# Decoder trunk on eight cores: another order of VectorE's and ScalarE's work between two blocks

## The chip, the cores and the metric

The kernel runs on the 8 cores of one Trainium2 chip. Each core computes 128 of the 1024 tokens from start to end, with the same program on its own data; the cores exchange nothing. The metric is the device time of one execution in microseconds (us), which is that of the slowest core.

## The reference, cut to what matters

The reference is a trunk of two layers, D = 1024, float32. Every layer is a mixer and a dense SwiGLU block, and each of these four blocks stands between two RMS norms:

```
for layer in range(DEPTH):
    a = rms_norm(h, g[0])
    y = attention heads @ w_out_even   (layer 0)   or   spatial_gating(a, ...)   (layer 1)
    h = h + rms_norm(y, g[1])
    f = swiglu(rms_norm(h, g[2]), w_ffn_in[layer], w_ffn_out[layer])
    h = h + rms_norm(f, g[3])
```

So there are three places at which a block's output `y` is normed, added to `h`, and the sum, with the next norm's gain, becomes the input of the next block's matrix products. The prediction calls them the first boundary (attention to the first SwiGLU), the second (first SwiGLU to spatial gating) and the third (spatial gating to the second SwiGLU). The kernel puts the scale 1/rms of the next norm behind the next product, so that the next input needs only `y`, its own scale and `h`.

## The kernel before

**Numbers and weights.** Each product is made of three bf16 matmuls: high half of the weights by high half of the input (L333), low by high (L334), high by low (L335). Weights come in groups of 128x2048 float32 (1 MB). SyncE loads a group into one of up to eight staging buffers `w_stage` (L279) as soon as the group that stood there before has been split. ScalarE copies the high half to bf16, `w_hi` (`his`, `split_hi`, L294), and VectorE subtracts it for the low half, `w_lo` (`los`, `split_lo`, L300). `his(act, n)` makes all high halves up to group n that are not made yet, `los(dve, n)` the low ones. `w_hi` and `w_lo` have eight slots in this part of the program, so a group can be split once TensorE is done with the group eight earlier. In the staging area, a group in the stretch around a boundary waits for the split of the group five or eight before it.

**Order of the work.** Every engine works through a list written by hand; nothing is scheduled. Each engine takes its instructions strictly in that order and waits at the one whose semaphore is missing.

**A boundary.** `boundary(b, ...)` stands once in ScalarE's list (from L1151) and once in VectorE's (from L1436), for b = 0, 1, 2, and for b = 3 in a short form at the end. ScalarE squares the two halves of `y` (`junk`, L1159), GpSimd makes the scale from the sums (`small`, L543, L534, L538), and then, quarter by quarter (four quarters of 256 columns):

- VectorE makes the quarter of the next input, `hg` (`next_in`, L1464), from `ygg` = y times gains. `y_gain(0)` has made the half of `ygg` for quarters 0 and 1, `y_gain(1)` (L1450) makes that for quarters 2 and 3.
- ScalarE makes the high half `hi_tok` of the quarter (`feat_hi`, L1118), VectorE the low half `lo_tok` (`feat_lo`, L1416).
- TensorE transposes both (`turn_feat`, L854) into one of two PSUM banks, and ScalarE copies the result to `featT` (`feat_copy`, L1122). Transposition i needs copy i-2 to be done.
- TensorE multiplies a quarter with the next block's weights, six matmuls a quarter in the first product. It runs transpositions 0 and 1, six matmuls of quarter 0, transposition 2, six of quarter 1, transposition 3, six of quarter 2, six of quarter 3. Before this it has run some spare matmuls (`keep_warm`, L940).

ScalarE's list, between the copies, also holds high halves of weights; `split` is the first group of them, and `after` the last group for which a slot is free. Before the quarters, the second and third boundaries have one of them more (`if b`). VectorE's list, behind the quarters, holds `los(dve, split + 3)`, then the update of `h` itself (`yg` L1478, `h` L1481), then more `los`. ScalarE squares the new `h` (L1175), GpSimd makes the next norm's scale of it (L534, L538), and the first use of this scale is `sg` (L1186, the gate) in a SwiGLU block and `v` (L1218, gelu) in the spatial gating block.

**After a boundary.** In the SwiGLU block VectorE makes the product `f` (L1491), further `los`, then the low half of `f` (`f_part`, L1498), and TensorE transposes that (L915) after two more of its products.

Of the kernel before, what the change touches and what calls it, by code (L numbers as in the profile page):

```python
# [19 lines left out]
QUARTERS = 4  # L20
# [108 lines left out]
class Chain:  # L129
# [10 lines left out]
    def link(self, eng, ins):  # L140
        self.note(ins)
        eng.wait_ge(self.sem, self.n)


class Core:
# [232 lines left out]
    def program(self):  # L378
# [14 lines left out]
        def quarter(buf, c):  # L393
            return buf[:, c * QW:(c + 1) * QW]
# [4 lines left out]
        with nc.Block() as block:  # L399
# [584 lines left out]
            def _(act):  # L984
# [135 lines left out]
                def feat_copy(s, i):  # L1120
                    act.wait_ge(q["feat_turned"], QUARTERS * s + i + 1)
                    act.activation(self.featT[:, FEAT_ORDER[s][i], :, :].rearrange("p k n -> p (k n)"),  # L1122
                                   self.bank_bf(4 + i % 2)[:, 0:4 * P], ACT.Copy).then_inc(q["feat_copied"], 1)
# [27 lines left out]
                def boundary(b, last_group, split=GROUPS):  # L1151

                    after = min(last_group + 1 + AHEAD, GROUPS)
                    for c in range(2):
                        if c:
                            act.wait_ge(self.w_used, last_group + 1)
                        else:
                            act.wait_ge(q["y_first"], b + 1)
                        act.activation(self.junk[:, c * HALF:(c + 1) * HALF], self.ps[:, OUT_BANK[b] + c, :], ACT.Square,  # L1159
                                       scale=ROOT_D, accum_out=self.stat(2 * b, 2 * c)).then_inc(q["y_squared"], 1)  # L1160
                    if b:
                        self.his(act, min(split + 1, after))
                    if b < 3:
                        for c in range(QUARTERS):
                            act.wait_ge(q["hg_done"], QUARTERS * b + c + 1)
                            feat_hi(b + 1, c, self.hg)
                            if c in (1, 2):
                                feat_copy(b + 1, c - 1)
                        self.his(act, min(split + 1, after))
                        for c in (2, 3):  # L1170
                            feat_copy(b + 1, c)
                            self.his(act, min(split + c, after))
                        self.his(act, min(split + 5, after))
                        act.wait_ge(q["h_done"], b + 1)
                        act.activation(self.junk[:, :], self.h[:, :], ACT.Square, scale=ROOT_D, accum_out=self.stat(2 * b + 1, 0)  # L1175
                                       ).then_inc(q["h_squared"], 1)
# [63 lines left out]
            def _(dve):  # L1240
# [195 lines left out]
                def boundary(b, last_group, split=GROUPS):  # L1436
# [3 lines left out]
                    after = min(last_group + 1 + AHEAD, GROUPS)  # L1440
# [22 lines left out]
                    def next_in(c):  # L1463
                        dve.scalar_tensor_tensor(out=quarter(self.hg, c), in0=quarter(self.ygg, c), scalar=r,  # L1464
                                                 in1=quarter(self.h_gain, c), op0=ALU.mult, op1=ALU.add
                                                 ).then_inc(q["hg_done"], 1)

                    next_in(0)
                    next_in(1)
                    link(dve, y_gain(1))  # L1470
                    for c in range(QUARTERS):
                        if c < 2:
                            next_in(2 + c)
                        feat_lo(b + 1, c, self.hg)
                    self.los(dve, min(split + 3, after))
                    for c in range(2):
                        part = slice(c * HALF, (c + 1) * HALF)
# [152 lines left out]
```

## Time and profile before

| | |
|---|---|
| three runs | 537.82, 540.4 and 581.98 us, median 540.4 us |
| profiled execution | 536.04 us |
| its span (slowest core, core 1) | 534.3 us, so 1.7 us lie around it |
| spans of the other cores | 525.5 to 531.2 us |
| TensorE, matmuls busy | 478.5 us, 90% of the span |
| VectorE busy | 440.9 us, 83% |
| ScalarE busy | 333.7 us, 62% |
| GpSimd busy | 130.4 us, 24% |
| weights and other loads | 120.88 MB read, 227 GB/s over the span |
| first, second and third boundary (first `hg`) | at 231.7, 341.5 and 431.0 us |

The span runs from the first to the last instruction of a core. Times in rows are microseconds from the span's start. Busy times of matmuls overlap, since they are pipelined: two that follow each other start closer than the duration that each shows. PE is TensorE's matmul part, PEld its weight load, DVE is VectorE, ACT ScalarE, POOL GpSimd, SPq SyncE's DMA queue.

### The profile page before, as it was taken

Reading aid. Unit: us, or ns where it says so; the run is one execution under the profiler, and the core shown is the slowest. Engines: PE = TensorE matmul, PEld = TensorE weight load, DVE = VectorE, ACT = ScalarE, POOL = GpSimd, SP = SyncE. Lnnn points to the kernel's source line nnn. Section 1 sums busy time; section 2 is a strip of 40 time slices with the busy share of each in tenths; the row PEclk is TensorE's granted clock in tenths of the full one; section 3 lists DMA queues with packets and bytes.
Section 4 is the critical chain, followed back from the end, with each engine's and each line's share of the span. In section 5 each row is a group of like instructions: output and inputs, shape, how many; then the busy total and the mean of one; then the engine's idle time right before and its main releaser. Section 6 shows DMA issues by size and latency. Waiting matters only on the chain.

```text
span 534.3 us, 7365 instructions; the slowest of 8 cores (525.5 to 534.3 us)
## 1 busy us (share of the span) xinstructions
PE 478.5 (90%) x2900; PEld 246.1 (46%) x2900; DVE 440.9 (83%) x505; ACT 333.7 (62%) x355; POOL 130.4 (24%) x90
## 2 busy tenths in 40 slices
PE   4999999997999789989699998698987888899995
PEld 2634555943445366554244433443453353444442
DVE  3954999968788898776869987788899978999993
ACT  4842562544553669866357866686856676887951
POOL 4700496571230369025100000111005012000000
PEclk9968999999698989989799999998998999999999
DMA  8999364020210205794988999977979999799941
GB/s 213 337 284 285 102 217 159 2 88 1 80 58 21 79 17 202 291 355 164 239 320 270 320 342 340 369 275 257 316 276 328 337 345 367 269 332 336 340 199 39
DMA packets 19793, 122.52 MB, mean 229 GB/s; under 512 B 2480, under 2 KB 3632, under 8 KB 6320
## 3 DMA queue, kind: packets, MB, share of 16 engines
q1 hardware_dynamic: 19456, 121.54, 67.5%
q10 hardware_dynamic: 304, 0.53, 0.4%
q8 instruction: 23, 0.38, 0.3%
q14 instruction: 10, 0.08, 0.1%
HBM read 120.88 MB, written 0.52 MB: 227 GB/s over the span
## 4 chain that ended last, share of the span: by engine, by line
PE 54%; DVE 23%; DMA 8%; ACT 7%; issue 3%; POOL 2%; SPq 1%; POOLq 0%; ACTq 0%; DVEq 0%
DVE w_lo L300 11%; PE ps L333 9%; PE ps L335 9%; PE ps L334 9%; DMA w_stage<-weights 6%; ACT w_hi L294 3%; PE ps L340 3%; PE ps L341 3%; PE ps L342 3%; DMA xT<-xT 2%; PE ps L675 2%; PE ps L774 2%; PE ps L747 2%; PE ps L655 2%; PE ps L651 2%
## 5 line engine op out<-in xcount | busy, mean ns | idle before, releaser
L300 DVE TENSOR_TENSOR w_lo<-w_stage,w_hi 128x2048 bf16<-128x2048 f32 (+1 forms) x91 | 210.3, 2346 | 21.0 <-ACT w_hi L294 20.8
L294 ACT ACTIVATE w_hi<-w_stage 128x2048 bf16<-128x2048 f32 (+1 forms) x101 | 187.4, 1891 | 16.4 <-DMA w_stage<-weights 16.4
L333 PE MATMUL ps<-w_hi,featT 128*128 128x512 bf16 x256 | 100.0, 390 | 5.3 <-DVE w_lo L300 3.6
L334 PE MATMUL ps<-w_lo,featT 128*128 128x512 bf16 x256 | 99.7, 389 | 0.0
L335 PE MATMUL ps<-w_hi,featT 128*128 128x512 bf16 x256 | 99.6, 389 | 0.0
L300 POOL TENSOR_TENSOR w_lo<-w_stage,w_hi 128x2048 bf16<-128x2048 f32 x12 | 49.0, 4087 | 27.2 <-ACT w_hi L294 27.0
L543 POOL TENSOR_SCALAR small<-small 128x1 f32<-128x1 f32 x4 | 4.7, 1165 | 188.7 <-ACT junk L1159 188.7
L333 PEld LDWEIGHTS ps<-w_hi,featT 128*128 128x128 bf16 x256 | 25.6, 100 | 36.2 <-DVE w_lo L300 4.9
L1302 DVE TENSOR_SCALAR_CACHE_REDUCE junk<-score,small 128x1024 bf16<-128x1024 f32 x31 | 39.6, 1278 | 1.0
L335 PEld LDWEIGHTS ps<-w_hi,featT 128*128 128x128 bf16 x256 | 25.6, 100 | 32.0 <-issue 3.4
L334 PEld LDWEIGHTS ps<-w_lo,featT 128*128 128x128 bf16 x256 | 25.6, 100 | 27.5 <-issue 2.2
L341 PE MATMUL ps<-xa,w_hi 128*128 128x128 bf16 (+1 forms) x128 | 35.5, 303 | 0.0
L340 PE MATMUL ps<-xa,w_hi 128*128 128x128 bf16 (+1 forms) x128 | 35.5, 303 | 0.0
L333 PE MATMUL ps<-w_hi,ffT 128*128 128x512 bf16 x88 | 33.5, 380 | 2.1 <-DVE w_lo L300 1.9
L342 PE MATMUL ps<-xa,w_lo 128*128 128x128 bf16 (+1 forms) x128 | 35.4, 302 | 0.0
L334 PE MATMUL ps<-w_lo,ffT 128*128 128x512 bf16 x88 | 33.4, 379 | 0.0
L335 PE MATMUL ps<-w_hi,ffT 128*128 128x512 bf16 x88 | 33.4, 379 | 0.0
L1076 ACT ACTIVATE aT<-ps 128x512 bf16<-128x512 f32 x32 | 18.5, 593 | 13.7 <-PE ps L774 13.5
L1370 DVE TENSOR_TENSOR aT<-ps,aT 128x512 bf16<-128x512 f32 x32 | 21.2, 686 | 6.9 <-ACT aT L1076 6.7
L1186 ACT ACTIVATE sg<-ps,small 128x256 f32<-128x256 f32 x22 | 10.4, 472 | 25.1 <-PE ps L335 22.6
L774 PE MATMUL ps<-ident,cum 128*128 128x128 f32 x96 | 16.5, 304 | 8.3 <-POOL cum L492 4.3
L589 PE MATMUL ps<-xT,w_idx 128*128 128x512 f32 x32 | 17.4, 672 | 7.2 <-DMA xT<-xT 7.2
(207 smaller groups left out, 900.3 us busy)
## 6 DMA issues: line engine op xcount, KB each, us to landing
w_stage<-weights SPq DMA_DIRECT2D x102, 1024.0 KB, 9.3
xT<-xT SPq DMA_DIRECT2D x8, 512.0 KB, 10.2
gain<-gains SPq DMA_DIRECT2D x7, 512.0 KB, 9.5
w_idx<-w_idx SPq DMA_DIRECT2D x8, 194.0 KB, 9.3
sw<-spatial_w SPq DMA_DIRECT2D x1, 1024.0 KB, 9.7
v_gain<-v_rows SPq DMA_DIRECT2D x1, 1024.0 KB, 11.3
v_bias<-v_rows SPq DMA_DIRECT2D x1, 1024.0 KB, 12.3
vis<-hidden SPq DMA_DIRECT2D x1, 512.0 KB, 19.9
```

The costliest lines, as they stand in the source:

```text
L294: eng.activation(hi, src, ACT.Copy).then_inc(self.hi_done, 1)
L300: eng.tensor_tensor(self.w_lo[SLOT_OF[g]][:, a:b], self.stage[STAGE_OF[g]][:, a:b], self.w_hi[SLOT_OF[g]][:, a:b], ALU.subtract).then_inc( ...
L333: pe.matmul(out, x_hi, hi, start=first, stop=False)
L334: pe.matmul(out, x_hi, lo, start=False, stop=False)
L335: return pe.matmul(out, x_lo, hi, start=False, stop=last)
L340: pe.matmul(out, hi, x_hi, start=first, stop=False)
L341: pe.matmul(out, hi, x_lo, start=False, stop=False)
L342: return pe.matmul(out, lo, x_hi, start=False, stop=last)
L774: ins = pe.transpose(self.ps[:, bank, j * P:(j + 1) * P], src[:, (4 * c + j) * P:(4 * c + j + 1) * P], self.ident[:, :])
L1076: act.activation(self.aT[n % 2][:, 0, c * HALF:(c + 1) * HALF], self.ps[:, turn_bank(n, c), :], ACT.Copy).then_inc(self.aT_hi[c], 1)
L1302: link(dve, dve.tensor_scalar(self.junk16[:, :], self.score[:, :], self.thr_f, None, ALU.is_ge, ALU.add, accum_out=self.count))
L1370: dve.tensor_tensor(self.aT[n % 2][:, 1, half], self.ps[:, turn_bank(n, c), :], self.aT[n % 2][:, 0, half], ALU.subtract).then_inc(self.aT ...
```

## The change

Two pieces of `boundary` are put in another order, in ScalarE's list and in VectorE's. No instruction is added or removed, none has another shape, and TensorE's, GpSimd's and SyncE's lists stay as they are.

```diff
@@ ScalarE, boundary(b) @@
                         for c in range(QUARTERS):
                             act.wait_ge(q["hg_done"], QUARTERS * b + c + 1)
                             feat_hi(b + 1, c, self.hg)
-                            if c in (1, 2):
-                                feat_copy(b + 1, c - 1)
-                        self.his(act, min(split + 1, after))
+                            if c == 1:
+                                feat_copy(b + 1, 0)
+                                feat_copy(b + 1, 1)
+                        self.his(act, min(split + 2, after))
                         for c in (2, 3):
                             feat_copy(b + 1, c)
-                            self.his(act, min(split + c, after))
+                        self.his(act, min(split + 3, after))
                         self.his(act, min(split + 5, after))
@@ VectorE, boundary(b) @@
                     next_in(0)
                     next_in(1)
+                    feat_lo(b + 1, 0, self.hg)
+                    feat_lo(b + 1, 1, self.hg)
                     link(dve, y_gain(1))
-                    for c in range(QUARTERS):
-                        if c < 2:
-                            next_in(2 + c)
-                        feat_lo(b + 1, c, self.hg)
+                    next_in(2)
+                    next_in(3)
+                    feat_lo(b + 1, 2, self.hg)
+                    feat_lo(b + 1, 3, self.hg)
                     self.los(dve, min(split + 3, after))
```

This is VectorE's list at the first boundary before; `ygg` is y times the gains, `hg` a quarter of the next input, `lo_tok` its low half.

```order
L1450 TENSOR_TENSOR ygg<-ps,gains_137 128x512 [waits y_squared,gains_ready]
L1464 SCALAR_TENSOR_TENSOR hg<-ygg,small,h_gain 128x256 [waits rstd_ready,dve_chain]
L1464 SCALAR_TENSOR_TENSOR hg<-ygg,small,h_gain 128x256
L1450 TENSOR_TENSOR ygg<-ps,gains_137 128x512 [waits y_squared]
L1464 SCALAR_TENSOR_TENSOR hg<-ygg,small,h_gain 128x256 [waits dve_chain]
L1416 TENSOR_TENSOR lo_tok<-hg,hi_tok 128x256 [waits feat_hi]
L1464 SCALAR_TENSOR_TENSOR hg<-ygg,small,h_gain 128x256
L1416 TENSOR_TENSOR lo_tok<-hg,hi_tok 128x256 [waits feat_hi] x3
```

And this is the same place after the change (its line numbers are one higher).

```order
L1451 TENSOR_TENSOR ygg<-ps,gains_137 128x512 [waits y_squared,gains_ready]
L1465 SCALAR_TENSOR_TENSOR hg<-ygg,small,h_gain 128x256 [waits rstd_ready,dve_chain]
L1465 SCALAR_TENSOR_TENSOR hg<-ygg,small,h_gain 128x256
L1417 TENSOR_TENSOR lo_tok<-hg,hi_tok 128x256 [waits feat_hi] x2
L1451 TENSOR_TENSOR ygg<-ps,gains_137 128x512 [waits y_squared]
L1465 SCALAR_TENSOR_TENSOR hg<-ygg,small,h_gain 128x256 [waits dve_chain]
L1465 SCALAR_TENSOR_TENSOR hg<-ygg,small,h_gain 128x256
L1417 TENSOR_TENSOR lo_tok<-hg,hi_tok 128x256 [waits feat_hi] x2
```

The low halves of quarters 0 and 1 moved ahead of the second `ygg`, which stood ahead of both before; those of quarters 2 and 3 follow both of their `hg`.

ScalarE's list at the first boundary before, from the third quarter's high half on; `featT` is the copy of a transposed quarter, `w_hi` the high half of a group of weights.

```order
L1122 ACTIVATE featT<-ps 128x512 [waits feat_turned]
L1118 ACTIVATE hi_tok<-hg 128x256 [waits hg_done]
L1122 ACTIVATE featT<-ps 128x512 [waits feat_turned]
L1118 ACTIVATE hi_tok<-hg 128x256 [waits hg_done]
L294 ACTIVATE w_hi_69<-w_stage_63 128x2048 [waits w_used,w_landed3]
L1122 ACTIVATE featT<-ps 128x512 [waits feat_turned]
L294 ACTIVATE w_hi_70<-w_stage_60 128x2048 [waits w_used,w_landed0]
L1122 ACTIVATE featT<-ps 128x512 [waits feat_turned]
```

The same place after the change.

```order
L1122 ACTIVATE featT<-ps 128x512 [waits feat_turned] x2
L1118 ACTIVATE hi_tok<-hg 128x256 [waits hg_done] x2
L294 ACTIVATE w_hi_69<-w_stage_63 128x2048 [waits w_used,w_landed3]
L294 ACTIVATE w_hi_70<-w_stage_60 128x2048 [waits w_used,w_landed0]
L1122 ACTIVATE featT<-ps 128x512 [waits feat_turned] x2
```

Both weight halves now stand ahead of the third and fourth copy. At the second and third boundary one weight half, which stood between these two copies, moved ahead of both:

```order
-L1122 ACTIVATE featT<-ps 128x512 [waits feat_turned]
-L1118 ACTIVATE hi_tok<-hg 128x256 [waits hg_done]
-L1122 ACTIVATE featT<-ps 128x512 [waits feat_turned]
-L1118 ACTIVATE hi_tok<-hg 128x256 [waits hg_done]
-L1122 ACTIVATE featT<-ps 128x512 [waits feat_turned]
+L1122 ACTIVATE featT<-ps 128x512 [waits feat_turned] x2
+L1118 ACTIVATE hi_tok<-hg 128x256 [waits hg_done] x2
 L294 ACTIVATE w_hi_71<-w_stage_63 128x2048 [waits w_used,w_landed3]
-L1122 ACTIVATE featT<-ps 128x512 [waits feat_turned]
+L1122 ACTIVATE featT<-ps 128x512 [waits feat_turned] x2
 L294 ACTIVATE w_hi_68<-w_stage_60 128x2048 [waits w_used,w_landed0]
```

This is ScalarE at the second boundary; the weight half `w_hi_68` and the two that follow it stand behind all copies, as before.

## Rows read from the trace of the kernel before

**Rows 1.** The page's DMA share in 40 slices, its chain that ended last, and core 1's clock.

```profile
DMA  8999364020210205794988999977979999799941
...
PE 54%; DVE 23%; DMA 8%; ACT 7%; issue 3%; POOL 2%; SPq 1%; POOLq 0%; ACTq 0%; DVEq 0%
...
core 1: 534.3 us, clock 0.951
```

**Rows 2.** Chain in order of time, core 1: start, length, what.

```profile
236.31 1.81 ACT w_hi L294
238.14 4.58 DVE w_lo L300 x2
...
345.61 0.43 PE ps L334
...
436.79 1.91 ACT w_hi L294
```

**Rows 3.** Timeline of the first boundary: start, length, engine, line, operation [idle before it].

```profile
231.71 0.88 DVE L1464 SCALAR_TENSOR_TENSOR hg<-ygg,small,h_gain 128x256 f32<-128x256 f32 x2 [0.64 <-POOL small L538]
232.23 0.81 ACT L1118 ACTIVATE hi_tok<-hg 128x256 bf16<-128x256 f32 x2 [2.59 <-DVE hg L1464]
232.51 0.68 DVE L1450 TENSOR_TENSOR ygg<-ps,gains 128x512 f32<-128x512 f32 x1
...
233.63 0.42 DVE L1416 TENSOR_TENSOR lo_tok<-hg,hi_tok 128x256 bf16<-128x256 f32 x1
...
234.20 0.27 PE L854 MATMUL ps<-ident_bf,hi_tok 128*128 128x128 bf16 x2 [2.16 <-DVE lo_tok L1416]
...
234.62 0.60 ACT L1122 ACTIVATE featT<-ps 128x512 bf16<-128x512 bf16 x1 [1.57 <-PE ps L854]
...
235.27 0.39 PE L333 MATMUL ps<-w_hi,featT 128*128 128x512 bf16 x1
...
236.20 1.91 ACT L294 ACTIVATE w_hi<-w_stage 128x2048 bf16<-128x2048 f32 x1
...
240.28 0.60 ACT L1122 ACTIVATE featT<-ps 128x512 bf16<-128x512 bf16 x1
...
242.64 1.40 DVE L1478 SCALAR_TENSOR_TENSOR yg<-ps,small,gain 128x512 f32<-128x512 f32 x2
```

**Rows 4.** Timeline, TensorE, behind the first boundary: the first transposition in the SwiGLU block.

```profile
258.63 0.61 PE L915 MATMUL ps<-ident_bf,f_part 128*128 128x128 bf16 x4 [5.52 <-DVE f_part L1498]
```

**Rows 5.** Timeline of the second boundary and of the first use of its scale.

```profile
345.10 0.51 PE L333 MATMUL ps<-w_hi,featT 128*128 128x512 bf16 x1
...
348.21 0.60 ACT L1122 ACTIVATE featT<-ps 128x512 bf16<-128x512 bf16 x1 [2.07 <-PE ps L854]
...
348.70 1.90 ACT L294 ACTIVATE w_hi<-w_stage 128x2048 bf16<-128x2048 f32 x1
...
351.14 0.10 PEld L333 LDWEIGHTS ps<-w_hi,featT 128*128 128x128 bf16 x1 [0.35 <-ACT featT L1122]
...
355.13 1.40 DVE L1478 SCALAR_TENSOR_TENSOR yg<-ps,small,gain 128x512 f32<-128x512 f32 x2
...
362.65 1.27 ACT L1218 ACTIVATE v<-ps,small 128x512 f32<-128x512 f32 x2 [2.37 <-POOL small L538]
```

**Rows 6.** Timeline of the third boundary.

```profile
434.57 0.39 PE L333 MATMUL ps<-w_hi,featT 128*128 128x512 bf16 x1
...
435.88 0.28 PE L854 MATMUL ps<-ident_bf,hi_tok 128*128 128x128 bf16 x2
...
439.23 0.10 PEld L333 LDWEIGHTS ps<-w_hi,featT 128*128 128x128 bf16 x1 [0.65 <-ACT featT L1122]
...
443.23 1.40 DVE L1478 SCALAR_TENSOR_TENSOR yg<-ps,small,gain 128x512 f32<-128x512 f32 x2
```

**Rows 7.** DMA issues of the stretch 226 to 228 us: count, KB, median us to landing.

```profile
w_stage<-weights SPq DMA_DIRECT2D x2, 1024.0 KB, 9.1
```

**Rows 8.** Core 1 over a stretch: busy times, granted clock, DMA share, GB/s.

```profile
235.30:246.00 10.70, 10.70 (x48) 4.90 (x49) 7.97 (x7) 6.25 (x8) 0.00 (x0) 0.84 0.88 350
```

## The prediction

> **What bounds the kernel now.** I read the busy times first, with TensorE at 90% of the span. But the chain that ended last lies on it for 54% only, 23% lie on VectorE and 7% on ScalarE [rows 1]. The reader is to see that the whole is not one engine's stretch, so each boundary has to be asked which engine ends last there. The chain in order of time answers it: at the first boundary it goes from a high half of weights to two low halves and on to `yg`, at the third again through a high half [rows 2]. So what decides behind a boundary is not when TensorE starts but when VectorE comes to `yg` and `h`, from which the next scale is made. The timeline behind the boundaries confirms it: TensorE idles 5.52 us for `f_part` behind the first [rows 4], and the gelu behind the second waits 2.37 us for GpSimd's scale [rows 5].
>
> Then I laid out the first boundary from its rows [rows 3]. Before the first matmul TensorE waits 2.16 us for the first `lo_tok`. Its high half is done at 232.23 + 0.41 = 232.64 (half of the pair's 0.81), but VectorE has put `ygg` (0.68) and a third `hg` (0.48) in between, so `lo_tok` starts at 233.63.
>
> **The change part by part.** Nothing is added or removed; both edits move work. I count from the first boundary's rows and carry the differences to the others, whose quarters have the same steps.
>
> *VectorE's edit.* The first `lo_tok` can start 0.03 after its high half, at 232.67 instead of 233.63: 0.96 earlier. The first transposition, the first copy and the first matmul (235.27) come 0.96 earlier with it: 234.31. `ygg` moves from 232.51 to 233.41, behind two `lo_tok` (starts 0.34 to 0.40 apart), so the last two `hg` end at 234.61 and 235.01.
>
> *ScalarE's first edit* (copies 0 and 1 in a row, then the last two high halves). Copy 0 starts at 234.62 - 0.96 = 233.66, copy 1 at 234.15, the high halves at 234.65 and 235.05, just behind their `hg`, and ScalarE is free for weights at 235.36 instead of 236.20: 0.84 earlier. The last `lo_tok` also comes 0.84 earlier. I take this 0.84 for all three boundaries.
>
> *ScalarE's second edit* differs by boundary.
>
> First boundary: both weight halves (1.91 each, starts 1.81 apart) go ahead of the last two copies. They run 235.36 to 237.27 and 237.17 to 239.08. VectorE follows with the low halves, 4.58 for the two [rows 2]: 237.30 to 239.59 and 239.51 to 241.80. `yg` starts at 241.78 instead of 242.64: **-0.86**. TensorE pays: its six matmuls and a transposition, twice, take 1.31 + 0.22 each at full clock (434.57 to 435.88 in [rows 6]), so it has used quarters 0 and 1 at 237.37, and copy 2 ends at 239.58. That is a new idle stretch of 2.3 us. The fourth copy now ends at about 240.1 (240.88 before), so TensorE starts on the last quarter at 239.63 + 1.31 = 240.94, when before it could not start before 240.88. Its net is nothing here, and what lies behind it hides even a loss: the 5.52 us of idle [rows 4]. Bounds: 0 if `yg` is held elsewhere, -0.86 if all of it goes through. I take -0.86, as the chain's own pieces lie on this path.
>
> The second weight half there must have landed by 237.17 (238.48 before). The two loads issued between 226 and 228 landed after 9.1 [rows 7], so between 235.1 and 237.1: just in time.
>
> Second boundary: the weight half that waited behind copy 2 (idle of 2.07 before that copy, then the half at 348.70 [rows 5]) fills that idle instead, at 345.19 to 347.09. Copy 3 no longer stands behind it. On TensorE the matmuls run here at half clock for a while, 0.43 a matmul [rows 2]; if that lasts to 348.6 as now, with the first matmul at 345.10 - 0.96 = 344.14, quarters 0 and 1 and the fourth transposition end at 348.9, copy 3 at 349.5, the next weight half at 351.4, its low half (2.29) at 353.7. `yg` starts at 353.65 instead of 355.13: **-1.5**. At full clock the same sum gives 352.4, -2.75. If only TensorE's part counted it would be -0.97 (last quarter at 350.17, not 351.14). I take -1.5, because half clock is what the rows show.
>
> Third boundary: the weight half moves from 436.79 [rows 2] to 434.67, ending at 436.57. The first matmul comes at 433.61, quarters 0 and 1 and the transpositions end at 436.65. Copy 2 ends at 437.07 (a new idle of 0.45 on TensorE), copy 3 at 437.57; the next weight half ends at 439.37, its low half at 441.85, so `yg` starts at 441.8 instead of 443.23: **-1.45**. TensorE alone would gain 0.84 (last quarter at 438.40, not 439.23 [rows 6]). I take -1.45, since the chain passes this half; bounds -0.84 and -1.45.
>
> **A rule against the row.** VectorE's instructions start 0.08 before the one ahead ends: two `hg` of 0.48 take 0.88 [rows 3]. The Trainium skill, VectorE: DVE Perf Modes, section "The DRAIN you can't avoid", says that after every operation the next waits until the pipe is empty, which would cost each moved instruction its full length. By that reading the third `hg` would come some 0.24 later than I have it, and each boundary would win about 0.6 instead of 0.84, in all 0.7 less. The row decides for the overlap.
>
> **The sum.** 0.86 + 1.5 + 1.45 = 3.8 us. Against the profiled execution: 536.04 - 3.8 = 532.2. That execution lies 0.8% below the median of the runs, 540.4. Of the four executions shown 581.98 stands far off and 536.04, 537.82 and 540.4 lie together; I take their middle as the kernel's usual time: 537.82 - 3.8 = **534.0 us**, 0.7% faster. What a measurement of this kernel can tell from no change is about 2%, so this counts as no change.
>
> **The rivals.**
>
> *The gain is absorbed* (18%). Only what TensorE gets directly counts, because something else ends last where I follow `yg` (loads, above all at the first boundary: if the second half's load lands after 237.17, ScalarE stands still, and the third copy, the low half and `yg` stand behind it). For it: the page's DMA share stands at nine tenths or near it in most slices behind the first boundary [rows 1], and [rows 7] leave 0.1 us in the worse case. Against it: the idle of [rows 4] is ended by VectorE, not by a load. Time: 0 + 0.97 + 0.84 = 1.8 less, 536.0 us; none at all is 537.8.
>
> *TensorE's clock turns for the better* (10%). This core was granted 0.951 [rows 1]; shorter idle ahead of the first matmul could spare the half clock of the second boundary. Then -2.75 counts there, and TensorE's part of the first and second gets 1.7 each (eight matmuls at 0.43 instead of 0.22), of which one lies on a path that decides. Time: 537.8 - 0.86 - 2.75 - 1.45 - 1.7 = 531.0 us.
>
> *The new idle stretches cost clock, slower than before* (10%). Place: the 2.3 us hole that copy 2 leaves at the first boundary and the 0.45 at the third, in front of products that keep TensorE busy without a pause. Price: a stretch at half clock takes 0.43 a matmul instead of 0.22 [rows 2]; the one at the second boundary, eight matmuls long, costs 1.7. It decides from the third such stretch more, where TensorE is the bound: 3 x 1.7 - 3.8 = 1.3, so 539.1 us, with five 542.5 us. For it: the granted clock is 0.84 over the stretch behind the first matmul of this boundary [rows 8], where the idle ahead was only 2.16 [rows 3], and the hole is as long. Against it: behind the first boundary 5.52 us of slack take up three of them.
>
> The Trainium skill, TensorE: Matmul & The Clock Gate, Part 1, has it that the halved clock is the default state and that activity lifts it, so it speaks for this rival and against putting weights ahead of copies. By it one could expect one more stretch at half clock behind the hole, 1.7 on TensorE, within the slack.
>
> *The change doesn't do what it says* (part of the absorbed case): if the transpositions, not `lo_tok`, set copy 0, nothing moves ahead of it. The 2.16 us that `lo_tok` ended speak against it.
>
> **How the numbers follow.** My forecast has 62%: its own range is 532 to 537, from 2.5 to 5.1 gained and 2 us of difference between executions. With the absorbed case (18%), better clock (10%) and worse clock (10%) the range is 529.0 to 541.0: 537.82 - 5.1 - 3.1 below, where no core lags as core 1 does here (the next is at 531.2, not 534.3), and 539.1 with an execution like that of 540.4 above. Faster by over 2% (under 529.6 against 540.4) takes the best of the clock case and a low execution, 4%; slower by over 2% needs over 551, 2%; within 2% is 94%.
>
> **What would show it.** In the profile of the changed kernel, counted from each boundary's first `hg`: first `lo_tok` at 0.96 (1.92 before), first matmul at 2.6 (3.56), first weight half at 3.65 (4.49 at the first boundary). At the first boundary copy 3 ahead of `h` follows copy 2 directly, TensorE idles about 2.3 us for copy 2, and `yg` comes at 10.07 (10.93). At the second, no wait for copy 3 and `yg` at 12.1 (13.59); at the third `yg` at 10.8 (12.22) with an idle of 0.45 for copy 2. The wait for `f_part` behind the first boundary stays near 5. Wrong would be: `yg` as late as before at two of the boundaries, a wait of ScalarE for a load in front of the last two copies, or a granted clock under 0.94 on most cores.

## The result and the profile after

| | before | changed |
|---|---|---|
| timed runs, median | 539.22 us (4) | 533.08 us (4: 533.82, 533.78, 531.95, 532.38) |
| ratio to the kernel before | | 0.9885, 95% interval 0.9839 to 0.993 |
| the change timed again, with the experiments | 537.23 us (35) | 532.25 us (12), ratio 0.9922, interval 0.989 to 0.9954 |
| span of the profiled execution | 534.3 us | 532.1 us |

Some executions of this program, of either kernel, come out up to 10% longer, with the cores of one half of the chip at a lower granted clock; the ratios leave those out, and the high ends of the runs are of this kind.

The second pair has more executions and the narrower interval: 0.8% of 537.23 is 4.2 us. The forecast was 3.8 us less, 534.0 us. Both ratios lie within 2% of no change, as forecast.

The timeline of the first boundary after the change, on core 3, the slowest, answers to [rows 3]. VectorE's line numbers are one to three higher than before.

```profile
232.86 0.88 DVE L1465 SCALAR_TENSOR_TENSOR hg<-ygg,small,h_gain 128x256 f32<-128x256 f32 x2 [0.64 <-POOL small L538]
...
233.83 0.82 DVE L1417 TENSOR_TENSOR lo_tok<-hg,hi_tok 128x256 bf16<-128x256 f32 x2
234.40 0.27 PE L854 MATMUL ps<-ident_bf,hi_tok 128*128 128x128 bf16 x2 [1.22 <-DVE lo_tok L1417]
...
235.28 0.88 DVE L1465 SCALAR_TENSOR_TENSOR hg<-ygg,small,h_gain 128x256 f32<-128x256 f32 x2
...
235.47 0.39 PE L333 MATMUL ps<-w_hi,featT 128*128 128x512 bf16 x1 [0.37 <-ACT featT L1122]
...
236.52 3.70 ACT L294 ACTIVATE w_hi<-w_stage 128x2048 bf16<-128x2048 f32 x2
...
238.45 4.49 DVE L300 TENSOR_TENSOR w_lo<-w_stage,w_hi 128x2048 bf16<-128x2048 f32 x2 [1.38 <-ACT w_hi L294]
240.12 1.06 ACT L1122 ACTIVATE featT<-ps 128x512 bf16<-128x512 bf16 x2
...
240.75 0.39 PE L333 MATMUL ps<-w_hi,featT 128*128 128x512 bf16 x1 [2.07 <-ACT featT L1122]
...
242.86 1.40 DVE L1481 SCALAR_TENSOR_TENSOR yg<-ps,small,gain 128x512 f32<-128x512 f32 x2
```

Count from the first `hg` at 232.86. The first `lo_tok` starts at 0.97 (forecast 0.96), the first matmul at 2.61 (2.6), the first weight half at 3.66 (3.65), `yg` at 10.00 (10.07). The wait of TensorE for the first `lo_tok` went from 2.16 to 1.22, and the new idle for copy 2 is 2.07 (2.3). The two weight halves run without a pause on this core, so the second load had landed in time.

The timelines of the other two boundaries on the same core, which answer to [rows 5] and [rows 6]:

```profile
342.53 0.88 DVE L1465 SCALAR_TENSOR_TENSOR hg<-ygg,small,h_gain 128x256 f32<-128x256 f32 x2 [0.61 <-POOL small L538]
...
346.19 1.90 ACT L294 ACTIVATE w_hi<-w_stage 128x2048 bf16<-128x2048 f32 x1
...
349.89 0.60 ACT L1122 ACTIVATE featT<-ps 128x512 bf16<-128x512 bf16 x1 [0.94 <-PE ps L854]
350.38 5.50 ACT L294 ACTIVATE w_hi<-w_stage 128x2048 bf16<-128x2048 f32 x3
...
354.53 1.40 DVE L1481 SCALAR_TENSOR_TENSOR yg<-ps,small,gain 128x512 f32<-128x512 f32 x2
...
430.25 0.88 DVE L1465 SCALAR_TENSOR_TENSOR hg<-ygg,small,h_gain 128x256 f32<-128x256 f32 x2 [1.30 <-POOL small L538]
...
433.92 1.89 ACT L294 ACTIVATE w_hi<-w_stage 128x2048 bf16<-128x2048 f32 x1
...
436.35 0.39 PE L333 MATMUL ps<-w_hi,featT 128*128 128x512 bf16 x1 [0.27 <-ACT featT L1122]
...
440.99 1.41 DVE L1481 SCALAR_TENSOR_TENSOR yg<-ps,small,gain 128x512 f32<-128x512 f32 x2
```

At the second boundary `yg` stands at 12.00 (forecast 12.1), and the wait in front of the weights is now ScalarE's own 0.94 for the fourth transposition, which half clock makes late. On core 4, whose clock did not fall there, `yg` came at 10.74, as the forecast had it for full clock (10.84). At the third it stands at 10.74 (10.8), and the new idle of TensorE is 0.27 (0.45).

The chain in order of time of the changed kernel shows the path that the forecast followed, from the first boundary into the SwiGLU block:

```profile
236.52 1.91 ACT w_hi L294
...
238.45 4.49 DVE w_lo L300 x2
242.94 1.33 DVE yg L1481 x2
...
244.30 1.24 DVE h L1484
...
248.02 0.48 ACT sg L1187
248.50 1.81 ACT w_hi L294
...
250.33 8.13 DVE w_lo L300 x2
258.46 0.35 DVE f_part L1501
...
258.86 0.60 PE ps L915 x4
```

The reader is to see that no matmul of the first product is in it between `yg` and the transposition at 258.86. TensorE idled 4.98 us for that one on this core and on three others, and 3.3 us on the other four; before it was 5.52 on core 1 [rows 4] and 5.5 to 5.9 on all.

Now the time itself. I cut each core's span at the first `hg` of each boundary; the windows view shows the three stretches, first before (core 1), then after (core 3):

```profile
231.71:341.54 109.83, 98.23 (x487) 45.91 (x486) 88.31 (x75) 71.16 (x67) 12.01 (x8) 0.95 0.88 295
341.54:431.01 89.47, 77.31 (x387) 37.97 (x388) 79.17 (x70) 61.44 (x55) 12.41 (x9) 0.94 0.89 307
431.01:534.30 103.29, 91.82 (x467) 42.66 (x465) 89.70 (x80) 70.69 (x68) 4.53 (x5) 0.99 0.79 276
```

```profile
232.86:342.53 109.67, 96.46 (x487) 45.18 (x486) 88.20 (x76) 71.11 (x67) 12.01 (x8) 0.97 0.94 300
342.53:430.25 87.72, 76.94 (x387) 37.88 (x388) 79.11 (x70) 61.91 (x55) 12.42 (x9) 0.94 0.93 306
430.25:532.10 101.85, 91.74 (x467) 42.68 (x465) 89.65 (x80) 70.95 (x68) 4.53 (x5) 0.99 0.82 284
```

The first number behind the colon-separated bounds is the length. One core is a poor witness in the first stretch, where the clock differs between cores, so the table below gives means over the eight cores of one profiled execution each, from the starts of `hg` and `yg` in each core's timeline. "y1" to "y3" is `yg` behind the first `hg`, "s1" to "s3" the stretch from the first boundary to the second, to the third, and to the end.

```
                               y1     y2     y3       s1      s2      s3
before                      11.09  13.70  12.21   109.32   89.29  103.31
changed                     10.00  12.07  10.74   108.65   87.54  101.85
changed, again              10.00  12.04  10.74   108.30   87.08  101.82
VectorE's edit only         10.48  12.39  11.27   109.34   87.32  102.35
ScalarE's edits only        11.01  13.47  11.78   109.35   88.19  102.86
weights back                10.08  12.06  11.27   108.18*  87.98  102.38
TensorE late                10.00  11.93  10.74   106.99   88.30  102.56
VectorE late                12.51  14.38  13.25   111.20   89.64  104.34
hole filled                 10.00  12.16  10.73   108.82*  87.43* 101.86*
h first                      7.80   6.37   6.33   105.51   84.69  100.73
h first, again               7.80   6.35   6.33   105.66   84.67  100.73
h first, hole filled         7.80   6.40   6.33   106.49   85.47  100.72
h first, no hole             7.80   6.38   6.33   107.47   85.09  100.78
h first, wait filled         7.80   6.40   6.33   105.31   85.27  100.68
```

(*Six cores. With the weights back, two whose granted clock was 0.92 and 0.91 are left out of s1; with the hole filled, two whose clock was 0.93 are left out of the whole row.) The cores of one execution scatter by 0.4 to 1.5 us (standard deviation) around s1 and s2, and by about 0.1 around s3. So s3 resolves a tenth of a microsecond and s1 hardly a half. Before and after differ by 0.7 to 1.0, 1.8 to 2.2 and 1.5 us, 3.9 to 4.7 in all.

The first stretch can be cut once more, at the first transposition of `f_part` (L915). The next table gives its start behind the first `hg`, what is left of s1 behind it, and the time that the clock records show at half clock (the lower of TensorE's two levels, 0.5 of the full clock) from 12 us behind the first `hg` to the second boundary, again as means over the cores.

```
                            f_part   rest of s1   half clock
before                       27.09      82.23        5.6
changed                      25.99      82.66        4.7
changed, again               26.00      82.30        4.7
VectorE's edit only          26.47      82.87        6.8
ScalarE's edits only         27.00      82.35        6.8
TensorE late                 26.00      81.00        1.3
VectorE late                 28.51      82.69        8.7
hole filled (six cores)      25.99      82.83        6.8
h first                      24.58      80.93        1.8
h first, again               24.58      81.07        2.1
h first, hole filled         24.58      81.91        3.4
h first, no hole             24.58      82.89        6.0
h first, wait filled         24.98      80.34        0.1
```

Two things stand in it. In every kernel without `h` first the transposition starts 15.98 to 16.01 behind `yg`, on each core: VectorE sets that place. And the rest goes with the half clock in it: over the cores of all fourteen profiles (without the two slowed ones of the weights back) it is 80.3 us with under 1 us of half clock (23 cores), 81.9 with 3 to 4 us (32 cores) and 82.8 with 6 to 8 us (51 cores), each with a scatter of 0.7 to 0.8. Four cores with 10 us have 82.5; there a part of it lies inside the longer wait.

### The profile page after: what moved, and what is told of

Read it like the earlier page. It is cut to its first block, busy times and chain, and to the rows that moved or that the text cites. A ratio compares the mean times of both kernels' runs of the same rounds, so it can differ in the third digit from the quotient of the medians.

```text
span 532.1 us, 7365 instructions; the slowest of 8 cores (522.3 to 532.1 us)
## 1 busy us (share of the span) xinstructions
PE 476.7 (90%) x2900; PEld 245.9 (46%) x2900; DVE 440.1 (83%) x505; ACT 334.8 (63%) x355; POOL 133.7 (25%) x90
## 4 chain that ended last, share of the span: by engine, by line
PE 48%; DVE 25%; DMA 9%; ACT 9%; issue 4%; POOL 3%; SPq 1%; POOLq 0%; ACTq 0%; DVEq 0%
DVE w_lo L300 12%; PE ps L333 8%; PE ps L335 8%; PE ps L334 8%; DMA w_stage<-weights 6%; ACT w_hi L294 4%; DVE cum L1363 3%; DMA xT<-xT 3%; PE ps L675 2%; PE ps L774 2%; PE ps L608 2%; PE ps L651 2%; PE ps L655 2%; PE ps L653 2%; PE ps L747 2%
## 5 line engine op out<-in xcount | busy, mean ns | idle before, releaser
L1069 ACT ACTIVATE cum<-soft 128x1024 f32<-128x1024 f32 x8 | 8.5, 1058 | 23.4 <-DVE soft L1364 23.4
```

## The experiments

My theory (A) was that `yg` and `h` on VectorE decide behind each boundary, the rival (B) that TensorE's earlier first matmul does, and a second rival that loads take up what the first boundary gives.

**The change again**, as the yardstick of the next three kernels.

> The change once more, as the yardstick for the next three kernels on the same chip. Theory A (the chain over yg on VectorE sets the gain) and theory B (TensorE's earlier first matmul sets it) both expect what its first profile shows: yg at 10.0, about 12.0 and 10.74 us behind the first hg of the three boundaries, and 4 to 6 us less than the kernel before.

Measured: 532.25 us, 0.9922 (0.989 to 0.9954), 4.2 us less. The three `yg` as expected.

**VectorE's edit only.** ScalarE's list is the old one:

```diff
-                            if c == 1:
-                                feat_copy(b + 1, 0)
-                                feat_copy(b + 1, 1)
-                        self.his(act, min(split + 2, after))
+                            if c in (1, 2):
+                                feat_copy(b + 1, c - 1)
+                        self.his(act, min(split + 1, after))
```

(with the second `his` back in the loop over copies 2 and 3, as before).

> VectorE's new order with ScalarE's old list. The first matmul comes 0.96 earlier at each boundary (2.6 us behind the first hg). On ScalarE the third high half must wait for its hg, so the first weight half at the first boundary comes at about 4.1 instead of 4.49. Theory A: yg comes 0.4 earlier at the first boundary, 1.0 at the second and 1.0 at the third, so the stretches from boundary to boundary and to the end shrink by just these, together 2.4 us less than before. Theory B: each stretch shrinks by 0.96 wherever yg is, together 2.9.

Measured: 534.21 us, 0.9964 (0.9929 to 1.0). The first matmul came at 2.62. `yg` came 0.61, 1.31 and 0.94 earlier; s3 shrank by 0.96, which both theories allow, s2 by 1.97, and s1 not at all: the transposition of `f_part` came 0.62 earlier, and the rest of s1, with more half clock in it, took 0.64 longer. This kernel can't tell A from B. Its interval overlaps with that of the whole change; that VectorE's edit alone is worth less shows at the third boundary, where s3 is 0.5 longer than with the whole.

**ScalarE's edits only.** VectorE's list is the old one:

```diff
-                    feat_lo(b + 1, 0, self.hg)
-                    feat_lo(b + 1, 1, self.hg)
                     link(dve, y_gain(1))
-                    next_in(2)
-                    next_in(3)
-                    feat_lo(b + 1, 2, self.hg)
-                    feat_lo(b + 1, 3, self.hg)
+                    for c in range(QUARTERS):
+                        if c < 2:
+                            next_in(2 + c)
+                        feat_lo(b + 1, c, self.hg)
```

> ScalarE's new order with VectorE's old list. The first matmul stays at 3.56 us behind the first hg. Theory A: yg at about 11.05 at the first boundary (0.1 later than before), 13.0 at the second (0.6 earlier), 11.75 at the third (0.5 earlier), together 1.0 us less than before. Theory B: nothing changes, as the first matmul doesn't move.

Measured: 537.22 us, 0.9995 (0.9969 to 1.002). The third boundary, on core 0:

```profile
429.50 0.88 DVE L1465 SCALAR_TENSOR_TENSOR hg<-ygg,small,h_gain 128x256 f32<-128x256 f32 x2 [1.30 <-POOL small L538]
...
441.28 1.40 DVE L1479 SCALAR_TENSOR_TENSOR yg<-ps,small,gain 128x512 f32<-128x512 f32 x2
```

`yg` stands at 11.78 (expected 11.75), 0.43 earlier than before, and s3 shrank by 0.45 with the first matmul where it was (3.56). That speaks for A at the third boundary. `yg` at the second came at 13.47, not 13.0, since the fourth transposition, which comes late at half clock, held up ScalarE there (1.81 us on core 3, where `yg` came at 14.0). The whole is within the interval of no change.

**Weights back.** The change, but the weight half stands behind the third copy again:

```diff
-                        self.his(act, min(split + 2, after))
+                        self.his(act, min(split + 1, after))
                         for c in (2, 3):
                             feat_copy(b + 1, c)
-                        self.his(act, min(split + 3, after))
+                            self.his(act, min(split + c, after))
```

> VectorE's new order and ScalarE's first edit (copies 0 and 1 in a row), but the weight half back behind the third copy. Theory A: yg at 10.1 at the first boundary (10.0 with the whole change), about 12.1 at the second (12.0), 11.15 at the third (10.74), so 0.5 us slower than the whole change, most of it behind the third boundary; TensorE's idle of 2.07 ahead of the third quarter at the first boundary is gone, and nothing is won by that. Theory B and the theory that the hole at the first boundary costs: the kernel is as fast as the whole change or up to 2 us faster.

Measured: 535.37 us, 0.9947 (0.9922 to 0.9972). All three `yg` came within 0.12 of the expected places, and s3 is 0.53 to 0.56 longer than with the whole change, as `yg` there is 0.53 later. s1 is the same within its scatter, without TensorE's hole; half clock behind the wait for `f_part` is 6.2 us on these six cores. So of the change's 1.47 at the third boundary, ScalarE's weights ahead of both copies are worth 0.53; at the first they are worth nothing that can be seen.

**TensorE late.** Twenty spare matmuls in front of the third quarter of each boundary's first product; their results are not used.

```diff
+                        if n == 0 and k == 4:
+                            keep_warm(20)
                         hi, lo = feat_chunk(s, k, FEAT_ORDER[s])
```

> The change, with 20 spare matmuls (4.7 us) on TensorE ahead of the third quarter of the first product at each boundary; their results are not used. At the first boundary 2.1 of them fill the idle stretch, so TensorE is 2.6 late; at the others about 4.5. Theory A: behind the first boundary 5 us of idle for f_part take it all up, the stretch to the second boundary grows by under 0.3; behind the second and third about 3 us of idle for weights and f_part take a part, and these stretches grow by 1.5 to 2.5 each. Theory B: the three stretches grow by 2.6, 4.5 and 4.5. If the hole cost clock at the first boundary, the first stretch would even shrink.

Measured: 536.54 us, 0.9916 (0.9871 to 0.996), the ratio of the change itself. On core 5:

```profile
230.11 4.68 PE L942 MATMUL ps<-ident,ones 128*128 128x128 f32 x40
...
250.44 0.40 PE L917 MATMUL ps<-ident_bf,f_part 128*128 128x128 bf16 x4 [2.70 <-DVE f_part L1503]
```

The 4.68 us of spare work sit at every boundary, and TensorE still waits 2.70 for `f_part`. s1 did not grow but shrank by 1.3 to 1.7, s2 grew by 0.8 to 1.2 and s3 by 0.7, each less than expected. B falls: of 4.7 us more on TensorE at most 1.2 come through at a boundary, so 0.96 less at its start cannot be what the change won. That the sum stays is owed in part to the clock: at the first boundary the place of `f_part` is unchanged (26.00), and what shortened s1 lies behind it, where half clock fell from 4.7 to 1.3 us.

**VectorE late.** Two operations more in front of `yg`; what they write is overwritten.

```diff
                     self.los(dve, min(split + 3, after))
+                    for _ in range(2):
+                        link(dve, dve.tensor_tensor(self.yg[:, :], self.hg[:, :], self.h[:, :], ALU.add))
```

> The change, with two more operations of 1.22 us on VectorE ahead of yg at each boundary, whose results are overwritten. Theory A: yg comes 2.4 later and all of it goes through, so each of the three stretches (first to second boundary, second to third, third to the end) grows by 2.2 to 2.6, the whole by 7. Theory that loads take up what the first boundary gives: the first stretch grows by under 1, the others by 2.4. Theory B: under 1 everywhere, since TensorE's first matmul is where it was.

Measured: 544.48 us, 1.0059 (1.0009 to 1.011) of the kernel before, 7.4 us above the change by the two ratios and 7.1 to 8.0 by the stretches. The third boundary on core 4:

```profile
435.35 2.48 DVE L1480 TENSOR_TENSOR yg<-hg,h 128x1024 f32<-128x1024 f32 x2
437.86 1.41 DVE L1483 SCALAR_TENSOR_TENSOR yg<-ps,small,gain 128x512 f32<-128x512 f32 x2
```

The 2.5 us went through at all three boundaries: s1 grew by 2.6 to 2.9, s2 by 2.1 to 2.6, s3 by 2.5. A holds, and the rival in which loads take up what the first boundary gives falls: there the delay goes through in full.

**h first.** If VectorE's way to `h` decides, it should be shortened. `yg` and `h` go ahead of all low halves but one, and ScalarE squares `h` ahead of its last two weight halves:

```diff
                         self.his(act, min(split + 3, after))
-                        self.his(act, min(split + 5, after))
                         act.wait_ge(q["h_done"], b + 1)
...
+                        self.his(act, min(split + 5, after))
...
-                    self.los(dve, min(split + 3, after))
+                    self.los(dve, min(split + 1, after))
...
+                    self.los(dve, min(split + 3, after))
                     self.los(dve, min(split + 4, after))
```

> The change, with yg and h on VectorE ahead of all but the first low half of weights, and the square of h on ScalarE ahead of the last two weight halves. yg comes at about 7.8, 6.5 and 6.5 us behind the first hg (10.0, 12.0 and 10.74 now). Theory A: behind each boundary TensorE's idle shrinks, by 2.2 of its 5 at the first, by up to its 2.6 at the second, by 1 to 1.5 at the third, so 4 to 6 us less than the change in all. Theory B, or if the low halves that come later are missed or their staging buffers come free late: no gain, or up to 3 us slower.

Measured: 529.09 us, 0.977 (0.9697 to 0.9843). `yg` came at 7.80, 6.37 and 6.33. s1 shrank by 2.8 to 3.1, s2 by 2.4 to 2.9, s3 by 1.1, 6.3 to 7.1 in all against the change, more than expected. The first use of the second boundary's scale, with the change on core 3 and then with h first on core 5:

```profile
362.05 1.27 ACT L1219 ACTIVATE v<-ps,small 128x512 f32<-128x512 f32 x2 [2.37 <-POOL small L538]
...
367.57 0.39 PE L333 MATMUL ps<-w_hi,featT 128*128 128x512 bf16 x1 [2.18 <-DVE w_lo L300]
```

```profile
340.12 0.88 DVE L1465 SCALAR_TENSOR_TENSOR hg<-ygg,small,h_gain 128x256 f32<-128x256 f32 x2 [0.61 <-POOL small L538]
...
346.59 1.40 DVE L1481 SCALAR_TENSOR_TENSOR yg<-ps,small,gain 128x512 f32<-128x512 f32 x2
...
355.46 1.26 ACT L1219 ACTIVATE v<-ps,small 128x512 f32<-128x512 f32 x2
```

With the change `v` comes 19.52 behind the first `hg` and waits for the scale; with h first it comes at 15.34, and no wait for the scale stands there. Not all of what `yg` won arrives. At the first boundary `yg` came 2.2 us earlier and `f_part` 1.4; the other half of what s1 won is less half clock behind it (1.8 us for 4.7). At the second `yg` won 5.7 us and s2 2.4 to 2.9, at the third 4.41 and only 1.1: there A ends, and something else is the bound. It was not traced.

> The version with h first once more, as the yardstick for the other three and because its six executions so far leave a wide interval. Theory A expects 0.977 to 0.985 of the kernel before, and stretches of about 105.5, 84.7 and 100.7 us.

Measured again: 528.18 us, 0.9793 (0.9741 to 0.9846), with the same stretches within 0.2.

**Hole filled.** The shrinking of s1 with TensorE late asked for a reason. My guess (D) was that the hole at the first boundary costs clock.

```diff
+                        if s == 1 and n == 0 and k == 4:
+                            keep_warm(9)
                         hi, lo = feat_chunk(s, k, FEAT_ORDER[s])
```

> The change, with 9 spare matmuls (2.1 us) in TensorE's idle stretch ahead of the third quarter at the first boundary only; their results are not used. Theory D, formed from the kernel with late TensorE: the idle stretch costs clock, and filled with matmuls it leaves fewer stretches at half clock at 234 to 243 and 248 to 260 us, so the way from the first to the second boundary shrinks by 1 to 1.5 (108.3 to 108.7 with the change) and the rest stays. Theory A alone: no change, since yg stays at 10.0 and 5 us of idle for f_part lie behind.

Measured: 539.44 us, 0.9923 (0.988 to 0.9966), the ratio of the change. s1 is 108.82, no less than the change's 108.30 and 108.65. D falls. The wait for `f_part` on core 4 stands at its full length:

```profile
232.23 2.23 PE L942 MATMUL ps<-ident,ones 128*128 128x128 f32 x18
...
252.58 0.61 PE L917 MATMUL ps<-ident_bf,f_part 128*128 128x128 bf16 x4 [4.98 <-DVE f_part L1503]
```

The granted clock tells where it went. Time at half clock, mean of the eight cores, around the first boundary and behind it (12 us and more behind the first `hg`): 2.1 and 4.7 us in the second profile of the change, 0 and 6.8 with the hole filled (six cores), 0 and 1.3 with TensorE late. Where the hole costs no clock, TensorE is at its wait for `f_part` earlier, waits longer (4.98, where a core that was slowed has 3.3), and half clock lasts longer behind that wait. With TensorE late the wait is down to 2.7.

**h first with the hole filled**, and **without the hole** (at the first boundary the second weight half stands behind copies 2 and 3):

```diff
-                        self.his(act, min(split + 2, after))
+                        self.his(act, min(split + (2 if b else 1), after))
```

> h first, and the 9 spare matmuls at the first boundary. Theory D: the first stretch shrinks from 105.5 to 104 to 105, the others stay at 84.7 and 100.7. Theory A alone: as with h first.

> h first, and at the first boundary the second weight half back between the third and the fourth copy, so that TensorE has its third quarter about 1.8 us earlier and the idle stretch goes without spare work. yg no longer needs that half there. Theory A and D: yg stays at 7.8, the first stretch is 0 to 1.5 shorter than with h first. If the half's place mattered for the loads behind it: up to 0.5 longer.

The list of this kernel has that half behind both copies, not between them as the expectation says; TensorE's hole is down to 0.27 us all the same (core 0).

Measured: 531.24 us, 0.9839 (0.9778 to 0.99), and 528.89 us, 0.9822 (0.9763 to 0.988). Neither beats h first. s1 is 106.49 and 107.47, against 105.51 and 105.66: both expectations missed, and in the second the sign was wrong. Without the hole the wait for `f_part` is 5.36 us on the mean of the cores, with it 2.5 to 2.7, and half clock behind it 6.0 us against 1.8 to 2.1. `f_part` is at 24.58 in all of these kernels, so the longer s1 lies behind it, and it goes with the half clock there.

**h first with the wait filled.** The last guess (E): fill the wait for `f_part` itself.

```diff
                         in_block(g0, n, s, n % 4)
+                        if n == 2 and layer == 0:
+                            keep_warm(12, 3)
```

> h first, and 12 spare matmuls (2.8 us) on TensorE in its idle stretch for f_part behind the first boundary (1.9 to 3.6 us long with h first), not in the hole; their results are not used. Theory E, formed from the kernel with late TensorE and from the hole that was filled for nothing: the clock falls behind this idle stretch, whatever happens in the hole, and with the stretch filled it stays at full speed at 246 to 260 us in most cores. First stretch 104 to 105 us, or up to 0.9 late where the idle was 1.9; with h first it was 105.5 and 105.7. Rival: only one stretch in some cores goes and the 0.9 are lost again, first stretch 105.5 to 106.5.

Measured: 531.68 us, 0.9785 (0.97 to 0.9871). On core 3 the transposition comes right behind the spare matmuls, at full clock:

```profile
255.49 2.84 PE L942 MATMUL ps<-ident,ones 128*128 128x128 f32 x24
258.17 0.39 PE L915 MATMUL ps<-ident_bf,f_part 128*128 128x128 bf16 x4
```

No core was at half clock behind that wait any more (0 us), as E had it. But s1 is 105.31, only 0.2 to 0.35 less, inside its scatter and between the two expectations. The stretch behind `f_part` did get 0.6 to 0.7 shorter (80.34), as E had it; but the spare work lasted longer than the wait in five cores, where `f_part` was transposed at 25.22, not 24.58, and that took back 0.4 on the mean.

## Why the prediction was right

**What bounds.** Right, and shown from both sides: 2.5 us more in front of `yg` went through at each boundary (2.1 to 2.9), of 4.7 us more on TensorE at most 1.2 did. It holds for what the change won; `yg` another 2 to 6 us earlier brought less than that.

**VectorE's edit and ScalarE's first.** The 0.96 and 0.84 came as worked out (first matmul 2.61, first weight half 3.66), at all three boundaries. Choosing the overlap of 0.08 over the rule of the Trainium skill (VectorE: DVE Perf Modes, "The DRAIN you can't avoid") was borne out: behind the two `lo_tok` and the second `ygg` the third `hg` starts 2.42 behind the first (235.28), just where the prediction has it, and by the rule, as the prediction estimates from it, it would have come 0.24 later.

**First boundary, -0.86.** `yg` came at the forecast place, but the term was mis-sized for the average core: `yg` before was at 11.09 there, not 10.93, because in half of the cores half clock held up the third copy, and with it the second weight half. On core 0, whose first `hg` is at 225.30, that copy comes 6.59 behind it, where core 1 has 6.29 (at 238.00):

```profile
231.89 0.60 ACT L1122 ACTIVATE featT<-ps 128x512 bf16<-128x512 bf16 x1 [0.19 <-PE ps L854]
232.39 1.90 ACT L294 ACTIVATE w_hi<-w_stage 128x2048 bf16<-128x2048 f32 x1
```

So `yg` moved by 1.09, and the transposition of `f_part` by 1.09 to 1.10 with it. What arrived at the second boundary was 0.67 and 1.02 in two executions, since the rest of s1 was 0.43 and 0.07 longer than before, with no more half clock in it: that is scatter. The same cut tells why the single edits left s1 where it was: `f_part` came 0.62 and 0.09 earlier, and the rest, with 6.8 us of half clock for 5.6, took it back.

**Second boundary, -1.5.** `yg` moved by 1.63 to 1.66, s2 shrank by 1.75 to 2.21. The difference is clock. TensorE's next long idle there ends 13.03 or 13.04 behind `yg` on every core, before and after; on core 1 before:

```profile
368.16 0.39 PE L333 MATMUL ps<-w_hi,featT 128*128 128x512 bf16 x1 [2.60 <-DVE w_lo L300]
```

From there to the third boundary it is 61.5 to 61.7 us where the clock stays full and 62.5 to 62.9 where it falls, 62.55 on the mean before, 62.43 and 62.01 with the change. One step of this part missed: there was to be no wait for copy 3, and ScalarE waited 0.94 for it on core 3. That the mean of `yg` fits the forecast place (12.07 for 12.1) is in part luck, for it averages cores from 10.74 to 13.06, as half clock fell there or not.

**Third boundary, -1.45.** `yg` moved by 1.47 and s3 by 1.46 to 1.49; what is left of s3 behind `yg` is 91.1 in both kernels.

**The idle stretches.** 2.3 and 0.45 were 2.07 and 0.27, both a little too large. That the first is hidden by the wait for `f_part` was right, since `f_part` comes 25.98 to 26.01 behind the first `hg` on every core, slowed or not. That this wait stays near 5 held for half of the cores; the four that half clock slowed in front of it had 3.3. The rival of the lost clock had its mechanism: half clock did appear behind the hole in four cores of the first profile and five of the second. Its price did not come: the half clock in front of the wait for `f_part` is hidden by that wait, and a core slowed there waits less and has less half clock behind it (3 to 4 us for 6 to 8).

**The time.** The sum of 3.8 lies within the interval of the longer measurement (2.5 to 5.9 us of 537.23), and 534.0 is 1 to 2 us above the medians measured. In the first comparison the interval begins at 3.8. The ends of the stated range are a little off its own terms, which give 529.6 and 541.7, not 529.0 and 541.0.

## What to carry to other kernels

Where a norm's scale is made behind the product that needs it, look for the engine that makes the scale, not for the one that is busiest: here the 1.1 to 1.7 us that the change won on VectorE ahead of `h` came through within the scatter, and so did 2.5 us lost there, while of 4.7 us lost on TensorE at most 1.2 did. Cut a stretch at a place whose distance from the suspected engine is the same on every core, as `f_part` 16.0 and `w_lo` 13.03 behind `yg`: what then still differs between cores and kernels is the clock. Lay out a boundary by the starts of instructions, and where the clock does not fall in between, the places in the new order can be foretold to a tenth. Then delay each engine on purpose once: the two kernels that did this showed where to cut, and the version with `h` first won 2.1 to 2.3% where the change had won 0.8 to 1.2%.

## What the runs showed of the hardware that I had not expected

Half clock costs nothing in front of a longer wait and costs time behind it. TensorE's two idle stretches behind the first boundary trade half clock with each other: 2.1 us in front of the wait for `f_part` and 4.7 behind it with the hole, 0 and 6.8 with the hole filled, at no gain. Behind the wait the stretch to the second boundary grows from 80.3 us with next to none of it to 82.8 with 6 to 8 us, some 0.4 us for each microsecond of it. This is read from many kernels and cores; of the runs, TensorE late and the filled wait changed it and moved the rest as the others do (81.00 and 80.34).

Two low halves of weights take 8.13 us on VectorE in the chain above, at 250.33, when the pair at 238.45 takes 4.49. At that time GpSimd is at work, on core 3:

```profile
247.62 2.01 POOL L561 TENSOR_SCALAR_AFFINE_SELECT sw<-sw 128x2048 f32<-128x2048 f32 x1
249.60 2.36 POOL L528 TENSOR_TENSOR gains<-gain,gain 128x1024 f32<-128x1024 f32 x1
251.92 4.39 POOL L529 TENSOR_TENSOR h_gain<-h,gain 128x1024 f32<-128x1024 f32 x1
```

On the same core the same `h_gain` product takes 2.35 us at another place, beside other work of VectorE:

```profile
212.08 2.35 POOL L529 TENSOR_TENSOR h_gain<-h,gain 128x1024 f32<-128x1024 f32 x1
```

And of all low halves that VectorE makes on the eight cores in this profile, the 32 that run beside L528 or L529 take 3.56 to 4.45 us, and no other takes more than 2.35. So the two engines slow each other there, as far as such a comparison can show it; no run moved GpSimd's products away. These 3.6 us lie on the chain, and what moving them would bring is the next thing to try.
